# Weight pieces, normed inputs and hidden activations at stated distances modulo 512 bytes

### What does this kernel compute?

```python
def _rmsnorm(x, w):
    xf = x.astype(jnp.float32)
    y = xf * lax.rsqrt(jnp.mean(xf * xf, axis=-1, keepdims=True) + EPS)
    return y.astype(x.dtype) * w

def _swiglu(h, w_gate, w_up, w_down):
    return (jax.nn.silu(h @ w_gate) * (h @ w_up)) @ w_down

def first_block(x, c, ctx, c_ctx, ...):           # D_MODEL 2048, 256 latent + 256 context positions
        ...
        hc = _rmsnorm(ctx, norm_mix_w[l]) * (1 + csc_m) + csh_m
            _, hf, hb = _ssd_core(hc @ w_in[l][:, :SSD_IN], ..., h0, h0, False)
        ...
        hl = _rmsnorm(x, norm_mix_w[l]) * (1 + sc_m) + sh_m
        yl, _, _ = _mixer(hl @ w_in[l], rows, hf, hb, ...)      # SSD scan, box pooling, Fourier, gates, w_out
        x = x + g_m * yl
        x = x + g_f * _swiglu(_rmsnorm(x, norm_ffn_w[l]) * (1 + sc_f) + sh_f,
                              w_ffn_gate[l], w_ffn_up[l], w_ffn_down[l])       # D_FF 5632
    return _rmsnorm(x, final_norm_w)

def reference(x, ...):
    x = first_block(x, ...)
    return second_block(x, ...)                   # gated recurrence + windowed attention, w_out_2,
                                                  # then swiglu with w_gate_up_2, w_down_2
```

### Which lines change?

The piece buffers become 32 floats longer, and each is followed by a gap of 96 floats, so that all still begin at 0 modulo 128 floats. `split(p)` puts a piece at 0 (low) or at 32 (high) of its buffer, by its kind. `hT` and every `pair` (`dT`, `fT`, `hid`) begin at 80 modulo 128. The small constants, one transfer before, are held in five of the gaps and in a tensor of their own, with six transfers; some scratch moves into the sixth gap, and three others (`rawq`, `c2rs`, a part of `misc`) share or move. In `product` the moving input then stands 80 floats after a low piece and 48 after a high one; the number of matmuls is the same.

```diff
-SMALL = {}
-
-
-def _small(name, n):
-    SMALL[name] = (sum(w for _, w in SMALL.values()), n)
-
-
-for _n, _w in [("b_ada", 96), ("norm_mix_w", 16), ("norm_ffn_w", 16), ("conv_w", 120), ("conv_b", 24),
-               ("d_skip", 32), ("ssd_norm_w", 16), ("pool_scale", 16), ("final_norm_w", 16), ("c", 16),
-               ("c_ctx", 16), ("b_mod_2", 96), ("norm_mix_g_2", 16),
-               ("norm_ffn_g_2", 16), ("hg_lb_2", 32), ("hg_norm_g_2", 1), ("q_norm_g_2", 1),
-               ("k_norm_g_2", 1), ("attn_sink_2", 8), ("a_log", 1), ("dt_bias", 1)]:
-    _small(_n, _w)
-NSMALL = sum(w for _, w in SMALL.values())
+SMALL = [[("b_ada", 96)], [("b_mod_2", 96)],
+         [("norm_mix_w", 16), ("norm_ffn_w", 16), ("conv_b", 24), ("d_skip", 32)],
+         [("ssd_norm_w", 16), ("pool_scale", 16), ("final_norm_w", 16), ("c", 16), ("c_ctx", 16), ("hg_norm_g_2", 1),
+          ("q_norm_g_2", 1), ("k_norm_g_2", 1), ("attn_sink_2", 8), ("a_log", 1), ("dt_bias", 1)],
+         [("norm_mix_g_2", 16), ("norm_ffn_g_2", 16), ("hg_lb_2", 32)], [("conv_w", 120)]]
+PLACE = {n: (i, sum(w for _, w in group[:j]), w) for i, group in enumerate(SMALL) for j, (n, w) in enumerate(group)}
+NSMALL = [sum(w for _, w in group) for group in SMALL]
+BEGIN = [sum(NSMALL[:i]) for i in range(len(SMALL))]
+GAP = 96
+LINE = 128
+W_LOW, W_HIGH, MOVING = 0, 32, 80
 
...
@@ -624,7 +621,11 @@
 
 
 def program(nc, A, out, ctx):
+    top = [0]
+
     def sb(name, n, dt=F32, stack=ctx):
+        stack.callback(top.pop)
+        top.append(top[-1] + (n + 7) // 8 * 8)
         return stack.enter_context(nc.sbuf_tensor(name, [P, n], dt))
 
     M = Marks()
@@ -635,23 +636,32 @@
 
     raw_t = [sb(f"raw{i}", PIECE)[:, :] for i in range(NRAW)]
     raws = [Buf(t, f"raw{i}") for i, t in enumerate(raw_t)]
-    splits = [Buf((sb(f"whi{i}", PIECE, F32R)[:, :], sb(f"wlo{i}", PIECE, F32R)[:, :])) for i in range(NSPLIT)]
-    small = sb("small", NSMALL)
+    splits, gaps = [], []
+    for i in range(NSPLIT):
+        halves = []
+        for name in ("whi", "wlo"):
+            assert top[-1] % LINE == W_LOW
+            halves.append(sb(f"{name}{i}", PIECE + W_HIGH, F32R)[:, :])
+            gaps.append(sb(f"{name}{i}_gap", GAP)[:, :])
+        splits.append(Buf(tuple(halves)))
+    small = gaps[0:5] + [sb("conv_w", NSMALL[5])[:, :]]
+    near = gaps[5]
     cst = sb("cst", 5 * P)
     ident, ones, triF, triB, rotm = (cst[:, i * P:(i + 1) * P] for i in range(5))
     modv = sb("modv", 2 * 8 * 16)
     mv = modv[:, :].rearrange("p (l j k) -> p l j k", l=2, j=8)
+    misc = sb("misc", 64)
+    sb("hT_gap", (MOVING - top[-1]) % LINE)
     hT = [sb(f"hT{i}", 16 * 512, F32R)[:, :].rearrange("p (k n) -> p k n", k=16) for i in range(2)]
     res = sb("res", 16 * T)
     xR = res[:, :].rearrange("p (k n) -> p k n", k=16)
-    misc = sb("misc", 200)
-    e_eps = misc[:, 0:1]
-    av64 = misc[0:64, 1:2]
-    csil = misc[:, 16:48].rearrange("p (v k) -> p v k", v=2)
-    c2 = misc[:, 80:112].rearrange("p (k v) -> p k v", v=2)
-    avec = misc[:, 112:144].rearrange("p (v k) -> p v k", v=2)
-    sel = misc[:, 144:148].rearrange("p (v w) -> p v w", v=2)
-    lbv = misc[:, 168:200]
+    csil = near[:, 0:32].rearrange("p (v k) -> p v k", v=2)
+    c2 = near[:, 32:64].rearrange("p (k v) -> p k v", v=2)
+    e_eps = near[:, 64:65]
+    av64 = near[0:64, 65:66]
+    sel = near[:, 66:70].rearrange("p (v w) -> p v w", v=2)
+    avec = misc[:, 0:32].rearrange("p (v k) -> p v k", v=2)
+    lbv = misc[:, 32:64]
     lb, oml = lbv[:, 0:16], lbv[:, 16:32]
 
     scopes, names = [], [0]
@@ -670,6 +680,8 @@
         return carve(k * n, dt).rearrange("p (k n) -> p k n", k=k)
 
     def pair(k, n):
+        if top[-1] % LINE != MOVING:
+            carve((MOVING - top[-1]) % LINE)
         return [carve3(k, n, F32R) for _ in range(2)]
 
     def ring(n, make, after=None):
@@ -745,7 +757,7 @@
     mod_rings[1, 0], cond_rings[1, 0] = mod_rings[0, 5], cond_rings[0, 5]
     c2sq = ring(1, lambda: carve(PIECE), ("mod_v", 0, 1, 0, 1, KT - 1))
     c2tmp = [Buf(c2sq[0].t[:, i * T:(i + 1) * T], None, ("norm_a", "c2")) for i in range(2)]
-    c2rs = carve(T)
+    c2rs = F[0]["rs"]
     rs3 = mod_rings[0, 5][0].t[:, 0:T]
     leave()
 
@@ -774,7 +786,7 @@
     scope()
     ropec, ropes = carve(T), carve(T)
     amask = carve3(2, 512)
-    rawq = ring(3, lambda: carve(T), f6)
+    rawq = [Buf(cat[:, i, :], None, ("at_v", "cat", i)) for i in range(3)]
     way_sc, way_pT = [], []
     way_qp, way_st = [], []
     for _ in range(WAYS):
@@ -804,11 +816,20 @@
     pieces, beats = plan.pieces, ahead(plan)
 
     def sm(name, i=0, n=None):
-        o, w = SMALL[name]
-        return small[:, o + i:o + i + (w - i if n is None else n)]
+        group, o, w = PLACE[name]
+        return small[group][:, o + i:o + i + (w - i if n is None else n)]
 
     def bc(ap, n=64):
         return ap.unsqueeze(2).to_broadcast([P, ap.shape[1], n])
+
+    def split(p):
+
+        name, idx = pieces[p][0:2]
+        low = {"w_first": True, "w_in2_i": True, "w_in2_v": True, "w_in_s": idx[0] < 20,
+               "w_in2_s": 8 <= idx[0] < 24 or idx[0] > 47}.get(name, False)
+        o = W_LOW if low else W_HIGH
+        hi, lo = S.buf("split", p)[0], S.buf("split", p)[1]
+        return hi[:, o:o + PIECE], lo[:, o:o + PIECE]
 
     def done(t):
 
@@ -829,7 +850,8 @@
     def sp(e):
         g = Seen(e)
         M.engine = "sp"
-        e.dma_start(small[:, :], A["small"]).then_inc(*up("small_in", n=16))
+        for i, n in enumerate(NSMALL):
+            e.dma_start(small[i][:, 0:n], A["small"][:, BEGIN[i]:BEGIN[i] + n]).then_inc(*up("small_in", n=16))
         e.dma_start(cst[:, :], A["consts"]).then_inc(*up("cst_in", n=16))
 
         def ada(c, k):
@@ -1005,7 +1027,7 @@
             if t.kind in ("tok", "val", "vtok"):
                 return by_tokens(t, p, a, b, g0, last)
             rhs = of_res(t.idx[0]) if t.kind == "res" else of[t.kind](t.idx)
-            whi, wlo = S.buf("split", p)[0], S.buf("split", p)[1]
+            whi, wlo = split(p)
             if g0 == 0 and (a == 0 or t.bank is not None):
                 if t.bank is None:
                     S.take(rings[t.ring], "ps", t)
@@ -1393,7 +1415,7 @@
             S.take(splits, "split", p)
             S.free("split", p, by=("used", p))
             g.wait_ge(*at(S.sem("raw", p), "raw", p), *S.freed("split", p))
-            fn(S.buf("split", p)[0][:, 0:n], S.buf("raw", p)[:, 0:n], ACT.Copy).then_inc(*up("hi", p))
+            fn(split(p)[0][:, 0:n], S.buf("raw", p)[:, 0:n], ACT.Copy).then_inc(*up("hi", p))
 
         def silu(m):
             ns = 2 if m < 20 else 1
@@ -1818,7 +1840,7 @@
 
         def stage(p):
             n = pieces[p][3] - pieces[p][2]
-            hi, lo = S.buf("split", p)[0], S.buf("split", p)[1]
+            hi, lo = split(p)
             g.wait_ge(*at("hi", p))
             tt(lo[:, 0:n], S.buf("raw", p)[:, 0:n], hi[:, 0:n].bitcast(F32), ALU.subtract).then_inc(*up("lo", p))
```

More of the change, by code:

```diff
@@ L2444, in layout @@
     o["xT"], o["ctxT"], o["ctxT_2"] = tile(v["x"]), tile(v["ctx"]), tile(v["ctx_2"])
-    small = np.zeros((P, NSMALL), np.float32)
+    small = np.zeros((P, sum(NSMALL)), np.float32)
     def put(name, a):
-        s, n = SMALL[name]
+        group, s, n = PLACE[name]
+        s += BEGIN[group]
         small[0:a.shape[0], s:s + n] = a
```

### Where does the old version spend its time?

One profiled execution on the slowest core, in us unless ns is written; L12 is line 12 of the kernel. 1 busy time (PEld: TensorE's weight loads), 2 busy tenths in 40 slices (PEclk: granted clock), 3 DMA queues, 4 the chain that ended last, 5 costly groups with the idle time before them and its releaser, 6 DMA issues. The chain is left out here.

```text
span 3480.0 us, 58548 instructions
## 1 busy us (share of the span) xinstructions
PE 3342.8 (96%) x24792; PEld 3094.5 (89%) x24792; DVE 2386.6 (69%) x3388; ACT 1561.8 (45%) x2191; POOL 187.5 (5%) x356
## 2 busy tenths in 40 slices
PE   6989999899999999999999999999997999999999
PEld 3477788789999989999999988988886899999999
DVE  6776666547777777788887566776787677545554
ACT  2243545544444344443444455465454544334443
POOL 0000000001111000000000000001000000000000
PEclk8999999999999999999999999999999999999999
DMA  7632233548888768877787555655553588665565
GB/s 288 245 114 75 85 97 112 182 159 294 288 304 303 258 220 285 293 258 274 269 274 259 163 182 196 206 192 192 191 184 114 183 278 280 187 189 194 194 189 176
DMA packets 201717, 732.94 MB, mean 211 GB/s; under 512 B 22384, under 2 KB 22640, under 8 KB 200944
## 3 DMA queue, kind: packets, MB, share of 16 engines
q1 hardware_dynamic: 150912, 540.70, 45.8%
q0 software_dynamic: 49824, 183.52, 16.1%
q10 hardware_dynamic: 720, 4.98, 0.4%
HBM read 727.01 MB, written 2.10 MB: 210 GB/s over the span
## 5 line engine op out<-in xcount | busy, mean ns | idle before, releaser
L911 PE MATMUL ps<-hT,whi 128*128 128x256 f32 (+1 forms) x11360 | 2153.3, 292 | 0.0
L911 PEld LDWEIGHTS ps<-hT,whi 128*128 128x128 f32 x11360 | 1779.0, 190 | 61.7 <-issue 6.5
L911 PE MATMUL ps<-hT,wlo 128*128 128x256 f32 (+1 forms) x5680 | 1698.0, 299 | 59.0 <-DVE wlo L1823 23.7
L1823 DVE TENSOR_TENSOR wlo<-raw,whi 128x1024 fp32r<-128x1024 f32 (+1 forms) x978 | 1176.1, 1207 | 751.2 <-ACT whi L1396 747.9
L1396 ACT ACTIVATE whi<-raw 128x1024 fp32r<-128x1024 f32 (+1 forms) x978 | 1017.5, 1044 | 864.8 <-PE ps L911 856.1
L911 PEld LDWEIGHTS ps<-hT,wlo 128*128 128x128 f32 x5680 | 1074.0, 189 | 120.3 <-issue 77.5
L911 PE MATMUL ps<-t,whi 128*128 128x256 f32 x3136 | 559.6, 281 | 0.0
L911 PEld LDWEIGHTS ps<-t,whi 128*128 128x128 f32 x3136 | 482.0, 189 | 0.4
L911 PE MATMUL ps<-t,wlo 128*128 128x256 f32 x1568 | 445.0, 284 | 4.1 <-DVE wlo L1823 4.0
L911 PEld LDWEIGHTS ps<-t,wlo 128*128 128x128 f32 x1568 | 296.1, 189 | 5.5 <-DVE wlo L1823 4.9
L1838 DVE CUSTOM_DVE_ANT_0 t<-t,small 128x1024 f32<-128x1024 f32 x192 | 243.3, 1280 | 13.9 <-DMA t<-in_w_mod 12.2
(11 more groups left out here) (222 smaller groups left out, 1637.2 us busy)
## 6 DMA issues: line engine op xcount, KB each, us to landing
raw<-in_w_in_s SPq DMA_DIRECT2D x250, 512.0 KB, 4.8
t<-in_w_mod POOLq DMA_DIRECT2D x192, 512.0 KB, 4.9
raw<-in_w_ffn_gu SPq DMA_DIRECT2D x176, 512.0 KB, 5.3
raw<-in_w_gu SPq DMA_DIRECT2D x176, 512.0 KB, 4.7
t<-in_w_ada_r POOLq DMA_DIRECT2D x128, 512.0 KB, 5.5
t<-in_w_ada_s SPq DMA_DIRECT2D x64, 512.0 KB, 4.4
raw<-in_w_out SPq DMA_DIRECT2D x64, 512.0 KB, 4.5
raw<-in_w_ffn_down SPq DMA_DIRECT2D x64, 512.0 KB, 4.3
```

The source lines that it names most:

```text
L911: return e.matmul(o, l, r, start=start, stop=stop)
L1823: tt(lo[:, 0:n], S.buf("raw", p)[:, 0:n], hi[:, 0:n].bitcast(F32), ALU.subtract).then_inc(*up("lo", p))
```

### How long did it take before?

| | |
|---|---|
| median of three runs | 3485.8 us (3482.78 to 3490.85) |
| profiled execution | 3481.81 us, span 3480.0 us |
| TensorE matmul busy | 3342.8 us, 96% of the span, 24792 instructions |
| TensorE weight load busy | 3094.5 us, 89% |
| VectorE / ScalarE / GpSimd busy | 2386.6 us (69%) / 1561.8 us (45%) / 187.5 us (5%) |
| granted TensorE clock, mean | 0.983 |
| DMA | 732.94 MB, mean 211 GB/s |

### What was predicted before the run?

TensorE's own pace was taken as the bound where the change acts. The sum 22.6 + 4 - 1, about 26 us, and a small part of the disturbed stretch gave 3458 us, with a range of 3440 to 3482.

### Faster or slower?

Change in run time: -0.38%.

The changed kernel takes 3469.3 us (median of 20 runs, 3457.0 to 3496.3) against 3486.3 us for the kernel before (20 runs, 3480.1 to 3498.6). The medians lie 17 us apart (a quotient of 0.9951), where 28 us were forecast. The recorded ratio is 0.9962, with a 95% interval of 0.9944 to 0.9979, which is 13 us: faster, and clear of noise. The time is also less steady. Half of the 20 runs lie between 3457 and 3465 us, the rest between 3473 and 3497, so the median stands in the gap between two groups. The mean granted clock does not follow the times: it is 0.982 in a run of 3464.6 us and 0.986 in one of 3491.5 us.

A forecast was written before the change was run, and what follows sets the result against it.

The forecast's parts named there:

- what bounds it: Feed-forward stretches: TensorE's own pace, busy without a break at clock 1.00, sets the time, not piece conversion or DMA.
- the pairs' term: Down, Fourier and pool products, inputs moved from 120 to 48 past weights: 4704 times 4.8 ns, 22.6 us saved.
- products of an unchanged distance keep their time: The 256-wide products from hT stay 48 past their weights and should keep their time.
- the 512-wide products: Distance goes from 48 to 80: about 4 ns for each of some 1900, 7 us, of which 4 us counted.
- the small costs: Six small transfers and the shared scratch: 1 us longer in all.
- the slow stretch would lose a little of its time: First block's gate and up products, 1640 to 1820 us, at 117.5 ns: may fall back by some 9 us or spread.
- The other side: Slow pace is a state, takes half of 10000 hT products at +4.8 ns, pairs gain nothing: about 3510 us; slower 0.07.

The follow-up runs named there:

- the third trace: The changed kernel profiled once more with no edit, the third of its four traces: 3468.5 us.
- one trace of another layout: Changed kernel with one feed-forward weight piece of 33 at 120 from its input and every other piece high: 3478.3 us (8 runs).

### Why was the prediction only partly right?

**The main cause.** The change places the inputs of the down, Fourier and pool products 48 floats past their weights (modulo 128 floats, 512 bytes), as the normed inputs stood already, and no longer 120. Their 4704 products can then run at 113.3 ns and no longer at 118.3, which is 4704 x 5.0 = 23.5 us. Putting these inputs alone back took the whole gain away (3487.2 us, 0.9992 of before). But at this distance the products have two paces, 113.3 and 117.8 ns, at the same granted clock of 1.00. The pace can change at a break in the stream, where a product comes late, and holds until the next break. In four traces of the changed kernel 72 of 72 stretches of these products, joined without a break to products from the normed inputs on both sides, kept the pace they found, 30 of them the slow one. At the old distance of 120 they were always slow, and left the products behind them fast 36 times out of 36, 4 of these after a slow pace. So the gain is whole only where the fast pace holds, and the slow pace, which such a stretch used to end, now lasts through it: the same kernel took 3460.6 us with 3867 products in slow stretches, and 3480.1 us with 9000, at the same idle time of TensorE within 2.3 us.

**Right: what bounds it.** TensorE's pace was named as the bound, and the spans moved with TensorE's busy time alone. Its idle time was 137.2 us before and 139.0 to 141.6 us in four traces after.

**Right in size, not in certainty: the pairs' term.** It was put at 22.6 us. Where the fast pace holds the size is right: the second feed-forward, with 2112 of the 4704 products and fast in all four traces, fell from 723.0 to 712.5 us, 5.0 ns for each. The step that failed is the reading that all products at 48 past their weights have the pace of one fast stretch, 113.2 ns. In the four traces 583 to 1752 of the 4704 ran in slow stretches instead, at 117.8 ns, and gained almost nothing: at 4.5 ns each that takes 3 to 8 us off the 23.5. The row that contradicted the reading had been seen, gate and up products at 117.5 ns at that very distance, and was put down as a remainder of 9 us that might fall back. It was the second pace of that distance.

**Wrong: that products of an unchanged distance keep their time.** The 256-wide products from the normed inputs lie 48 past their weights in both kernels, but their pace also hangs on what went ahead. Before, each unbroken Fourier, pool or down stretch left them a fast pace (18 of 18). After the change it left what it found. In two of the four traces 1536 products, some 970 us into the span, were slow behind slow ones and took 180.8 us; with the pairs alone put back slow products came up there too, but the pair products behind them, at 120, left a fast pace, and the 1536 took 174.0. Not every slow stretch is of this kind. In two traces the first feed-forward was slow for its first 5231 products on end: 616.1 us, against 607.0 in the trace of before and 597.6 in the best trace of after. With the pairs put back it took 616.1 us as well, slow behind breaks and in the pairs themselves. Slow products from the normed inputs numbered 3281 before, 4789 with the pairs put back, and 3284, 7248, 3907 and 5377 in the four traces after; so few traces do not show that the change made them more in general.

**Partly luck: the number.** The sum of the prediction, some 26 us, is what the faster ten of the 20 runs show (3457 to 3465 us); the slower ten (3473 to 3497 us) put the median at 3469.3. That the median lies within the stated 3440 to 3482 us is in part chance: it stands in the gap between the two groups, and 8 of the 20 runs took more than 3482 us. That the slow pace holds those ten up is argued from the four traces, as of the 20 runs only one was traced.

**About right: the 512-wide products, and not shown: the small costs.** 4 us were counted for the 512-wide products. Their pace improved as read, from 233 to 229 ns, and over six traces with the new distance against two with the old one 3.5 us arrived on average. For the six small transfers and the shared scratch 1 us was put down, and no run shows it alone: TensorE's idle time is 1.8 to 4.4 us longer than in the one trace of before, and what of it they cost stays open.

**A draw and not a term: that the slow stretch would lose a little of its time.** The gate and up products of the first block's second half, 117.5 ns before, ran at 117.6 ns again in three of four traces, in the first of them behind a break of a quarter of a microsecond. In the third trace they took 115.5 ns on average.

**The other side.** The forecast's strongest way to a slower kernel was a slow pace that is a state and not the distance's doing. That was half of the truth: the state exists, but the pairs gained wherever the fast pace held. Its price was also too low, as the 10000 products it halves are those with the weights' high part alone; with the low part the 256-wide products from the normed inputs number 15168, and half of them at 4.8 ns would be 36 us and not 24.

**Open.** Which pace follows a break is not explained. Starts 192 to 194 ns apart, with the first feed-forward's unbroken stretch behind them, were followed by either. With one weight piece of 33 in the feed-forwards moved, so that the distance was 120, the slow pace did not end reliably (median 3477.3 us, 3457 expected): such a piece turned it fast, turned a fast one slow, or left either. The moved input had left a fast pace each time, so a rule in the distance alone is not enough. None of the four traces is of a run above 3481 us, and what locks in those of 3485 to 3496 us was not seen; a slow second feed-forward, 6287 products or 28 us, would be enough, and it did begin slow in one trace of another layout.

### What carries over to other kernels?

Read TensorE's pace from the starts of products in steady stretches, not from busy shares: 4% hid there in an engine that was busy all along. Before a fast stretch is taken as the effect of a placement, look for slow stretches at the same placement; one such row can mean a state, and a change that removes what resets it can make a kernel faster at its best and less steady. With a locked state, compare distributions and several traces, since one trace shows one draw.

### What was not expected of the hardware?

Matmuls of 128 x 128 by 256 columns, back to back at a granted clock of 1.00 (the 2.4 GHz level), took 113.3, 117.8 or 118.3 ns. Which of these held went with the distance between input and weight modulo 512 bytes (118.3 to 118.5 ns at 120 floats, whether the input or the weight was moved there; 113.3 or 117.8 at 48), and at 48 with a break up to thousands of products earlier: starts 170 ns apart instead of 113 were followed by 1967 products at 117.8 ns. 512 columns took 233 ns at a distance of 48 floats, and 229 at 80.

The Trainium skill, page "TensorE: Matmul & The Clock Gate", section "Back-to-back issue gap", gives a gap of N / 2.4 + 2.5 ns for a single matmul on a warm array, and says that in a stream the weight loads set the spacing too. An estimate from that formula for 256 columns is 109.2 ns; the traces show 113.3 at the best, and the measurement decides.

The Trainium skill, page "SBUF — State Buffer", section "Who interferes with whom", lists two read ports for TensorE, one for the moving operand and one for weight loads, and calls them independent. The traces agree only in part: moving the inputs of the down products from 48 to 120 floats past their weights took them from 113 to 118 ns, and moving single weight pieces with the inputs left in place did the same, so the place of one operand against the other had an effect here, and the measurement decides.
